# Two fused transformer blocks: the late modulation sums in four column quarters, and weight-slot signals carried by the next projection's first product

## The chip, the cores and the metric

The kernel runs on one core of one Trainium2 chip. The metric is the device time of one execution in microseconds (us); less is better. Five engines run side by side, each with its own order of instructions, and meet through semaphores: TensorE (PE, matrix products; its loads of the stationary operand are listed as PEld), VectorE (DVE), ScalarE (ACT), GpSimd (POOL) and SyncE (SP), which issues most of the loads from memory.

## The reference

Two transformer blocks run one after the other on 512 tokens of width 1024, all in fp32. In short:

```python
mod = silu(c) @ ada_w + ada_b                  # 6 x 1024 values
sh1, sc1, g1, sh2, sc2, g2 = split(mod, 6)
h = rms_norm(x, ln1_g) * (1 + sc1) + sh1
x = x + g1 * (concat(nsa_mixer(h @ w_in), moba_mixer(h @ w_in)) @ w_out)
h = rms_norm(x, ln2_g) * (1 + sc2) + sh2
x = x + g2 * sparse_moe(h)                     # 32 experts, 4 for each token
# second block
z = rms_norm(x, norm_w_2) @ w_in_2
x = x + concat(diff_attention(z), retention(z)) @ w_out_2
```

What matters here is `mod`: a row of 1024 values times a 1024 x 6144 matrix. Its first two sixths (sh1, sc1) are needed at the start. The other four (g1, sh2, sc2, g2) are first needed after the MoBA attention, at the first output projection. Each of the 24 chunks of `ada_w` holds 256 of the 6144 columns; a group of four chunks is one sixth.

## The kernel before

**Stages.** In order: loads, early modulation and first norm; the NSA projection (11 jobs) and NSA attention; the MoBA projection (12 jobs, numbered 0 to 11) and MoBA attention; the first output projection; the router; the experts, whose weights (384 loads of 1 MB) stream through a ring in on-chip memory; then the second block: the projection for differential attention (16 jobs) and that attention, the retention projection (12 jobs) and retention, and the second output projection.

**The ring.** Weights arrive in chunks of 1024 x 256 in twelve slots. SyncE issues the loads in one fixed order; ahead of each it waits until the slot's last content has been read, by `slot_used` where TensorE reads it (and by `ada_read` where VectorE does). TensorE adds one to `slot_used` with `slots_read`: a product of the identity's first 32 columns with two of its columns, written to a corner of a bank that nobody reads.

**A projection.** `pe_project` runs the jobs. A "T" job is eight products of a 128x128 weight tile with 512 tokens; a "V" job is sixteen products of 128 tokens with 256 columns. An fp32 product is two instructions in the profile. Ahead of job n TensorE waits for its chunk, and for the bank, which VectorE frees with `z_free`. A job whose result is normed by head ("norm") has a second part: ScalarE squares the result, TensorE forms the head means (L412) after the second product of the *next* job (in a "V" job after half of it), ScalarE takes the inverse root (L541, L542), and VectorE refines the root and multiplies (`refine_root_of`, L508 to L511, then L565). MoBA jobs 0 to 7 are normed T jobs, jobs 8 to 11 plain V jobs, which VectorE copies (L555). When the last job of a chunk has been issued, `slots_read` follows, and then whatever `after` holds for that job.

**Late modulation.** The chunks 8 to 23 of `ada_w` are summed on VectorE: `modulate_part` multiplies one 128-row part of a chunk by a value of silu(c) for each partition and adds it to `ada_sum[ch]` (L686 for the first part, L689 for the other seven), adding one to `ada_done`. The chunks 8 to 15 are done so during the NSA attention. For 16 to 23 `some_parts` does eight parts, one chunk, behind each of MoBA jobs 0 to 7 on VectorE, after the job's norm. What is left is the sum over the 128 partitions: `modulate` on TensorE multiplies each half of `ada_sum[ch]`, as the stationary operand, by a column of ones (L1413), which gives one column of `mod` in bank 5. `MOD_AFTER` puts it into the MoBA projection: sixteen such products after job 1 (chunks 8 to 15), two after each of jobs 2 to 9, where the step after job n needs the parts that VectorE does behind job n-2. At the projection's end VectorE adds the bias to 32 columns at once (L1956) and forms `a2` (L1957).

**Early modulation.** The first eight chunks go another way from the start (`modulate_rows`, L1424): the value is spread over 32 stationary columns, and four products write four 32-partition quarters of a bank. VectorE copies the rows (`early_sums`, L1821), `modulate_turned` (L1432) transposes them in two 128x128 pieces, and `early_mod` (L1826) picks one column of each quarter and adds the bias.

Of the kernel before, what the change touches and what calls it, by code (L numbers as in the profile page):

```python
# [12 lines left out]
P = 128  # L13
# [61 lines left out]
def two_block_layer(nc, x, vec_rows_in, misc_in, ada_w, w_in, nsa_cmp_pos, nsa_cmp_w1, nsa_cmp_w2, w_out, router_w,  # L75
# [12 lines left out]
    with ExitStack() as ctx:  # L88
# [316 lines left out]
        def pe_project(pe, jobs, h0=None, after={}, half={}):  # L405

            def mean(j):

                pe.wait_ge(z_sq, j["norm_at"] + 1)
                if j["norm_at"] >= 2:  # L410
                    pe.wait_ge(z_free, n_done_before(ALL_JOBS, j["norm_at"] - 2))
                pe.matmul(mean_bank(j)[:, :], head_mean[:, :], sq[j["norm_at"] % 2], start=True, stop=True)\  # L412
                  .then_inc(z_mean, 1)

            def gates(j):

                pe.wait_ge(gate_ok, 1)
                for i in range(NT):
                    mm = pe.matmul(z_bank(j)[:, 24 * i:24 * i + 24], gate_part[:, i * P:(i + 1) * P], fold[:, 0:24],
                                   start=True, stop=True)  # L420
                mm.then_inc(z_done, 1)
            waiting, folding = [], []
            first = next(j for j in jobs if j["kind"] == "T")
            for j in jobs:
                if j["at"] >= 3:
                    pe.wait_ge(z_free, j["at"] - 2)
                if j["name"]:
                    arrived(pe, j["name"], j["part"])
                if j["name"] == "q_nsa":
                    pe.wait_ge(q_in, 16 * 6)  # L430
                z = z_bank(j)
                if j["kind"] == "T":
                    for k in range(ND):
                        if j is first and h0 is not None:
                            pe.wait_ge(h_ok, h0 + k + 1)
                        w = chunk(j["name"], j["part"])[:, k, j["col"]:j["col"] + P]
                        mm = pe.matmul(z[:, :], w, hT[:, k, :], start=(k == 0), stop=(k == ND - 1))  # L437
                        if k == 1 and waiting:
                            mean(waiting.pop())
                        if k == 3 and folding:  # L440
                            gates(folding.pop())
                elif j["kind"] == "V":
                    wd = j["width"]
                    x = h_raw if j["how"] == "root" else hT
                    if j is da_values[0]:
                        pe.wait_ge(hs_ok, 3 * ND)
                    for n in range(S // wd):
                        for k in range(ND):
                            i = j["i0"] + n
                            mm = pe.matmul(z[:, n * wd:(n + 1) * wd], x[:, k, i * P:(i + 1) * P],  # L450
                                           chunk(j["name"], j["part"])[:, k, j["col"]:j["col"] + wd],
                                           start=(k == 0), stop=(k == ND - 1))
                        if n == 0 and waiting:
                            mean(waiting.pop())
                        if n == 0 and j["at"] in half:
                            half[j["at"]]()
                else:
                    pe.wait_ge(gate_in, 17)
                    for k in range(ND):
                        c = k % 4  # L460
                        mm = pe.matmul(z[32 * c:32 * (c + 1), :], gate_all[:, 24 * k:24 * k + 32], hT[:, k, :],
                                       start=(k < 4), stop=(k >= 4))
                    mm.then_inc(gate_t, 1)
                    if waiting:
                        mean(waiting.pop())
                    folding.append(j)
                if j["kind"] != "G":
                    mm.then_inc(z_done, 1)
                if j["last_of_chunk"]:
                    slots_read(pe)  # L470
                if j["how"] == "norm":
                    waiting.append(j)
                if j["at"] in after:
                    after[j["at"]]()
            if waiting:
                mean(waiting.pop())

        def slots_read(pe, n=1):

            pe.matmul(bank[7][0:32, 510:512], ident[:, 0:32], ident[:, 0:2], start=True, stop=True,  # L480
                      skip_group_check=True).then_inc(slot_used, n)
# [168 lines left out]
        def act_attend(act, steps):  # L650
# [16 lines left out]
            for st in steps[-2:]:  # L667
# [3 lines left out]
        EARLY_DVE = EARLY - len(ADA_PE)  # L671
        PARTS_A_JOB = 8


        MOD_AFTER = {n: [ADA_DVE[m] for m in range(EARLY_DVE, len(ADA_DVE))
                         if max(1, m - EARLY_DVE - O_NSA // ND + 2) == n] for n in range(1, 12)}
        MOD_AFTER = {n: parts for n, parts in MOD_AFTER.items() if parts}

        def modulate_part(dve, m):

            ch, k = ADA_DVE[m // ND], m % ND
# [161 lines left out]
        def pe_out(pe, r, name, res0):  # L843
            for t in range(0 if r else ND):
                if t >= 2:
                    pe.wait_ge(mixT_ok, t - 1)
                for i in range(NT):
                    mm = pe.transpose(bank[t % 2][:, i * P:(i + 1) * P], omix[:, i, t * P:(t + 1) * P], ident[:, :])
                mm.then_inc(mixT_t, 1)
            pe.wait_ge(mixT_ok, ND * (r + 1))  # L850
            for n in range(ND):
                if n % 2 == 0:
                    arrived(pe, name, n // 2)
                if n >= 3:
                    pe.wait_ge(res_ok, res0 + n - 2)
                for k in range(ND):
                    mm = pe.matmul(bank[2 + n % 3][:, :], chunk(name, n // 2)[:, k, P * (n % 2):P * (n % 2) + P],  # L857
                                   hT[:, k, :], start=(k == 0), stop=(k == ND - 1))
                    if r == 0 and k == ND // 2 and n in (ND - 3, ND - 1):
                        route_part(pe, range(4) if n < ND - 1 else range(4, ND - 1))  # L860
                mm.then_inc(out_t, 1)
                if r == 1 and n >= 2:
                    result_rows(pe, n - 2)
                if n % 2:
                    slots_read(pe)

        def route_part(pe, tiles):

# [530 lines left out]
        def _(pe):  # L1399
# [6 lines left out]
                                  ident[0:CMP_L // 2, 0:CMP_L // 2])  # L1406
            mm.then_inc(vec_t, 1)
            pe.wait_ge(vec_ok, 1)
            def modulate(parts):
                for ch in parts:  # L1410
                    pe.wait_ge(ada_done, (ADA_DVE.index(ch) + 1) * ND)
                    for m in (2 * ch, 2 * ch + 1):
                        mm = pe.matmul(bank[5][:, m:m + 1], ada_sum[ch][:, P * (m % 2):P * (m % 2) + P], ones[:, 0:1],  # L1413
                                       start=True, stop=True)
                mm.then_inc(mod_a, 1)

            def modulate_rows(ch):

                arrived(pe, "ada", ch)
                w = chunk("ada", ch).rearrange("p k c -> p (k c)").rearrange("p (k c n) -> p k c n", k=2, c=4)  # L1420
                for k in range(2):
                    r = 2 * (ch % 4) + k
                    for c in range(4):
                        mm = pe.matmul(bank[6 + ch // 4][QUAD * c:QUAD * (c + 1), 0:SW],  # L1424
                                       vecs[:, 80 + r:81 + r].to_broadcast([P, QUAD]), w[:, k, c, :], start=(r == 0),
                                       stop=(r == ND - 1))
                mm.then_inc(slot_used, 1)
# [76 lines left out]
            for g in range(2):  # L1504
                pe.wait_ge(c_ac, 5 + g)
                for i in range(NT):
                    mm = pe.matmul(bank[CMP_BANK[i]][:, SW * g:SW * g + SW], cmp_pT[:, g, P * i:P * i + P],
                                   vc_diag[:, g, :], start=True, stop=True)
                    if g == 1:
# [3 lines left out]
            pe.wait_ge(t_ok, O_NSA)  # L1513
            pe.wait_ge(o_acc, O_NSA)
            pe_project(pe, moba_jobs,
                       after={moba_jobs[n]["at"]: lambda parts=parts: modulate(parts) for n, parts in MOD_AFTER.items()})
            pe.wait_ge(z_free, moba_jobs[-1]["at"] + 1)
            pe_attend(pe, moba_steps)
            pe.wait_ge(o_acc, O_MOBA)
# [271 lines left out]
        def _(dve):  # L1791
# [158 lines left out]
            def some_parts(first):  # L1950
                for m in range(first, min(first + PARTS_A_JOB, len(ADA_DVE) * ND)):
                    modulate_part(dve, m)
            dve_project(dve, link, moba_jobs,
                        {j["at"]: lambda n=n: some_parts(EARLY_DVE * ND + O_NSA + PARTS_A_JOB * n) for n, j in enumerate(moba_jobs)})
            dve.wait_ge(mod_a, len(MOD_AFTER))
            link(dve.tensor_tensor(mod[:, 16:48], bank[5][:, 16:48], vecs[:, 16:48], ALU.add))  # L1956
            dve.scalar_tensor_tensor(out=a2, in0=mod[:, 32:40], scalar=1.0, in1=vecs[:, 56:64],  # L1957
                                     op0=ALU.add, op1=ALU.mult).then_inc(mod_ok, 1)
            dve.wait_ge(mod_ok, 2)
            dve_attend(dve, link, moba_steps)  # L1960
            def router_weights():
# [397 lines left out]
```

## Time and profile before

| | |
|---|---|
| three runs | 1900.96, 1905.12, 1905.35 us (median 1905.12) |
| profiled execution | 1898.13 us, its span 1896.2 us |
| TensorE busy | 1795.2 us, 95% |
| VectorE busy | 686.3 us, 36% |
| ScalarE busy | 388.5 us, 20% |
| read from memory | 481.08 MB |
| mean granted clock of TensorE | 0.985 |

The span is from the first to the last instruction of the program. Busy time is the union of an engine's instructions; matrix products are pipelined and their ends are modelled, so a busy TensorE can still be slowed by its clock. The granted clock is a share of full speed: 1.0 is 2.4 GHz and 0.5 is 1.2 GHz.

### The profile page before, as it was taken

What the parts mean: (1) busy time and instruction counts of PE and PEld (TensorE: products, weight loads), DVE (VectorE), ACT (ScalarE), POOL (GpSimd) and SP (SyncE); (2) the same over time, 40 slices, a digit from 0 to 9 for tenths busy, and PEclk for the clock granted to TensorE, in tenths of its full rate; (3) what the DMA queues carried; (4) which work ended last, traced back from release to release, by engine and by line L of the source; (5) the groups of instructions that cost most, each with busy time, mean ns of one, the idle gap of its engine ahead of it and who ended that gap; (6) DMA issues with size and microseconds to landing.
All of it is one profiled execution on the core that took longest, in us unless ns stands there. A gap on an engine that the chain in (4) does not pass through costs nothing.

```text
span 1896.2 us, 32235 instructions
## 1 busy us (share of the span) xinstructions
PE 1795.2 (95%) x13254; PEld 844.1 (45%) x13254; DVE 686.3 (36%) x1747; ACT 388.5 (20%) x910; POOL 139.2 (7%) x209
## 2 busy tenths in 40 slices
PE   5999999999999999999999989999999889989999
PEld 3567657746333332333233323333333274656854
DVE  3469775513223222232322213231313143296140
ACT  2127521602111111111111111011111022261110
POOL 2020000000010011001101101011010100000000
PEclk9999999997999999999999999999999999999999
DMA  9912231422999999999999999999999792100001
GB/s 322 296 45 90 90 107 47 185 78 100 338 386 395 402 405 400 405 387 401 399 402 401 401 404 399 405 390 388 406 402 414 291 309 67 45 1 1 1 0 45
DMA packets 133403, 495.25 MB, mean 261 GB/s; under 512 B 22587, under 2 KB 72677, under 8 KB 84104
## 3 DMA queue, kind: packets, MB, share of 16 engines
q1 hardware_dynamic: 116624, 466.91, 63.3%
q0 software_dynamic: 11264, 19.27, 4.3%
q10 hardware_dynamic: 5368, 7.00, 1.0%
q8 instruction: 106, 1.74, 0.4%
q14 instruction: 41, 0.34, 0.1%
HBM read 481.08 MB, written 17.43 MB: 263 GB/s over the span
## 4 chain that ended last, share of the span: by engine, by line
PE 69%; DMA 20%; DVE 7%; issue 2%; ACT 1%; SPq 1%; POOL 0%; ACTq 0%; DVEq 0%; POOLq 0%
PE bank L1593 22%; DMA ring<-in_exp_w_dram 18%; PE bank L1616 11%; PE bank L437 10%; PE bank L450 8%; PE bank L857 6%; DVE arena L720 2%; PE bank L639 1%; DVE arena L689 1%; DVE arena L805 1%; PE bank L1581 1%; PE bank L412 1%; DMA arena<-in_x_dram 1%; SPq L990 1%; PE bank L1566 1%
## 5 line engine op out<-in xcount | busy, mean ns | idle before, releaser
L1593 PE MATMUL bank<-ring,arena 128*32 128x512 f32 x5568 | 638.1, 599 | 28.4 <-DMA ring<-in_exp_w_dram 19.2
L1593 PEld LDWEIGHTS bank<-ring,arena 128*32 128x32 f32 x5568 | 170.2, 110 | 381.6 <-issue 329.9
L1616 PE MATMUL bank<-ring,arena 128*32 128x512 f32 (+1 forms) x3392 | 309.6, 518 | 16.9 <-DMA ring<-in_exp_w_dram 15.6
L1616 PEld LDWEIGHTS bank<-ring,arena 128*32 128x32 f32 x3392 | 109.7, 110 | 219.1 <-issue 172.5
L437 PE MATMUL bank<-hT,ring 128*128 128x512 f32 x448 | 201.5, 600 | 2.0 <-ACT hT L840 1.1
L1298 ACT ACTIVATE arena<-bank,mod,small 128x96 f32<-128x96 f32 (+2 forms) x256 | 87.4, 423 | 545.2 <-PE bank L1581 545.2
L2060 DVE COPY arena<-bank 128x8 f32<-128x8 f32 (+1 forms) x32 | 5.3, 164 | 363.1 <-PE bank L1566 353.2
L437 PEld LDWEIGHTS bank<-hT,ring 128*128 128x128 f32 x448 | 84.1, 191 | 101.3 <-issue 98.5
L450 PE MATMUL bank<-ring,hT 128*128 128x256 f32 (+1 forms) x640 | 128.2, 360 | 0.0
L2074 DVE TENSOR_TENSOR arena<-bank,arena 128x512 f32<-128x512 f32 x87 | 54.9, 683 | 189.1 <-PE bank L1593 189.1
L450 PEld LDWEIGHTS bank<-ring,hT 128*128 128x128 f32 x640 | 111.4, 190 | 15.2 <-issue 2.4
L857 PE MATMUL bank<-hT,ring 128*128 128x512 f32 x256 | 114.7, 603 | 1.4 <-ACT hT L904 0.7
L1152 POOL DMA_INDIRECT expert_sums<-arena,dst_r x50 | 78.2, 1563 | 437.9 <-issue 391.6
L2093 DVE STREAM_TRANSPOSE arena<-arena 128x768 f32<-128x768 f32 (+2 forms) x32 | 28.9, 904 | 140.7 <-PE bank L1616 140.6
L1143 POOL DMA_INDIRECT arena<-h_rows,src_i x32 | 32.4, 1013 | 578.7 <-PE bank L1581 467.2
L857 PEld LDWEIGHTS bank<-hT,ring 128*128 128x128 f32 x256 | 48.2, 193 | 58.8 <-issue 56.9
L639 PE MATMUL bank<-arena 128*128 128x128 f32 x480 | 72.0, 283 | 0.4
L1313 ACT ACTIVATE arena<-bank,arena 128x512 f32<-128x512 f32 (+1 forms) x52 | 29.4, 607 | 208.4 <-PE bank L1616 208.4
L639 PEld LDWEIGHTS bank<-arena 128*128 128x128 f32 x480 | 62.0, 194 | 4.7 <-ACT arena L657 3.4
L665 ACT ACTIVATE arena<-arena,mn 128x128 f32<-128x128 f32 (+3 forms) x96 | 53.8, 560 | 49.6 <-DVE mn L720 47.6
L1304 ACT ACTIVATE arena<-arena 128x768 f32<-128x768 f32 (+2 forms) x32 | 25.1, 784 | 148.5 <-DVE arena L2077 148.5
L689 DVE SCALAR_TENSOR_TENSOR arena<-ring,vecs,arena 128x256 f32<-128x256 f32 x112 | 54.0, 482 | 2.0
(405 smaller groups left out, 1517.6 us busy)
## 6 DMA issues: line engine op xcount, KB each, us to landing
ring<-in_exp_w_dram SPq DMA_DIRECT2D x384, 1024.0 KB, 27.5
ring<-in_ada_w_dram SPq DMA_DIRECT2D x24, 1024.0 KB, 11.8
ring<-in_w_in_dram SPq DMA_DIRECT2D x23, 1024.0 KB, 11.9
ring<-in_w_out_dram SPq DMA_DIRECT2D x8, 1024.0 KB, 5.1
arena<-in_x_dram ACTq DMA_DIRECT2D x1, 2048.0 KB, 17.2
ring<-in_w_in_dram SPq DMA_DIRECT2D x8, 256.0 KB, 5.1
expert_sums<-arena POOLq DMA_DIRECT2D x4, 512.0 KB, 4.2
h_rows<-arena ACTq DMA_DIRECT2D x4, 512.0 KB, 2.6
```

The costliest lines, as they stand in the source:

```text
L437: mm = pe.matmul(z[:, :], w, hT[:, k, :], start=(k == 0), stop=(k == ND - 1))
L450: mm = pe.matmul(z[:, n * wd:(n + 1) * wd], x[:, k, i * P:(i + 1) * P], chunk(j["name"], j["part"])[:, k, j["col"]:j["col"] + wd], start=( ...
L639: mm = pe.matmul(bank[6 + n % 2][:, 0:P], probT[n % 2][:, b * P:(b + 1) * P], st["v"](b), start=(b == 0), stop=(b == st["blocks"] - 1))
L665: act.activation(st["p"][:, 0:w], st["p"][:, 0:w], ACT.Exp, scale=-1.0, bias=mn[:, n % 4:n % 4 + 1], accum_out=ls[:, n % 4:n % 4 + 1]).the ...
L689: ins = dve.scalar_tensor_tensor(out=ada_sum[ch], in0=w, scalar=s, in1=ada_sum[ch], op0=ALU.mult, op1=ALU.add)
L720: dve.tensor_tensor_reduce(out=st["p"][:, 0:w], in0=bank[n % 3][:, 0:w], in1=st["bias"], scale=1.0, scalar=3e38, op0=ALU.add, op1=ALU.min, ...
L857: mm = pe.matmul(bank[2 + n % 3][:, :], chunk(name, n // 2)[:, k, P * (n % 2):P * (n % 2) + P], hT[:, k, :], start=(k == 0), stop=(k == ND ...
L1152: pool.indirect_dma_start(to, bass.IndirectOffsetOnAxis(index, 0), rows, None, bounds_check=limit, compute_op=ALU.add, oob_is_err=False).t ...
L1298: ins = act.activation(to[:, t, 0:rows], bank[6 + a][:, rows * k:rows * (k + 1)], ACT.Identity, scale=a2[:, t:t + 1], bias=mod[:, 24 + t:2 ...
L1593: mm = pe.matmul(bank[g][QUAD * c:QUAD * (c + 1), :].rearrange("p (h n) -> p h n", h=2), rowsT[:, k, QUAD * g:QUAD * (g + 1)], w[:, :, SW ...
L1616: mm = pe.matmul(bank[b][QUAD * c:QUAD * (c + 1), 0:width], rowsT[:, g, 2 * q + j, :], w[:, col:col + width], start=(q == 0 and j == 0), s ...
L2074: ins = dve.tensor_tensor(u_in[:, g, :], bank[g][:, :], b1_rows, ALU.add)
```

## The change

**Slot signals.** `slots_read` is no longer called after every chunk. The projection notes that a chunk has been read (`read.append(1)`), and the first product of the next job carries the increment of `slot_used`. The dummy product stays at the end of each projection and, in the NSA projection, where another step follows the job. `pe_out` does the same: the first product on a new chunk signals the one before, and one `slots_read` follows the loop.

**Late modulation.** The four groups g = 2 to 5 (chunks 4g to 4g+3) now go the way of the early ones. `modulation_sums(g)` on TensorE: four products with 32 columns of ones as the stationary operand, each with 256 columns of one chunk's `ada_sum`, into four quarters of bank 5. `modulation_row(g)` on VectorE copies these 128x256 values over `ada_sum[4g]`. `modulation_turned(g)` on TensorE transposes the two halves into bank 6. `modulation_column(g)` on VectorE picks a column of each quarter and adds the bias; group 4 also forms `a2`. `MOD_STEPS` says after which MoBA job each step stands: TensorE runs its step after the job's products, VectorE its counterpart after the job's norm and the job's eight parts.

```diff
             for j in jobs:
...
                         mm = pe.matmul(z[:, :], w, hT[:, k, :], start=(k == 0), stop=(k == ND - 1))
+                        if read:
+
+                            mm.then_inc(slot_used, read.pop())
...
                 if j["last_of_chunk"]:
-                    slots_read(pe)
+                    if j is jobs[-1] or (jobs is nsa_jobs and j["at"] in after):
+                        slots_read(pe)
+                    else:
+                        read.append(1)
...
-        MOD_AFTER = {n: [ADA_DVE[m] for m in range(EARLY_DVE, len(ADA_DVE))
-                         if max(1, m - EARLY_DVE - O_NSA // ND + 2) == n] for n in range(1, 12)}
-        MOD_AFTER = {n: parts for n, parts in MOD_AFTER.items() if parts}
-
+        MOD_STEPS = {1: [("sums", 2)], 2: [("turned", 2), ("sums", 3)], 3: [("turned", 3)], 6: [("sums", 4)],
+                     7: [("turned", 4)], 9: [("sums", 5)], 10: [("turned", 5)]}
...
                 for k in range(ND):
                     mm = pe.matmul(bank[2 + n % 3][:, :], chunk(name, n // 2)[:, k, P * (n % 2):P * (n % 2) + P],
                                    hT[:, k, :], start=(k == 0), stop=(k == ND - 1))
+                    if k == 0 and n and n % 2 == 0:
+                        mm.then_inc(slot_used, 1)
...
-                if n % 2:
-                    slots_read(pe)
+            slots_read(pe)
...
-            def modulate(parts):
-                for ch in parts:
-                    pe.wait_ge(ada_done, (ADA_DVE.index(ch) + 1) * ND)
-                    for m in (2 * ch, 2 * ch + 1):
-                        mm = pe.matmul(bank[5][:, m:m + 1], ada_sum[ch][:, P * (m % 2):P * (m % 2) + P], ones[:, 0:1],
-                                       start=True, stop=True)
+            def modulation_sums(g):
+
+                pe.wait_ge(ada_done, (ADA_DVE.index(4 * g + 3) + 1) * ND)
+                for c in range(4):
+                    mm = pe.matmul(bank[5][QUAD * c:QUAD * (c + 1), 0:SW], ones[:, 0:QUAD], ada_sum[4 * g + c], start=True,
+                                   stop=True)
                 mm.then_inc(mod_a, 1)
 
+            def modulation_turned(g):
+                pe.wait_ge(ada_sb, g + 1)
+                for j in range(2):
+                    mm = pe.transpose(bank[6][:, P * j:P * (j + 1)], ada_sum[4 * g][:, P * j:P * (j + 1)], ident[:, :])
+                mm.then_inc(ada_t, 1)
+
+            def modulation_steps(n):
+                for step, g in MOD_STEPS[n]:
+                    (modulation_sums if step == "sums" else modulation_turned)(g)
...
             pe_project(pe, moba_jobs,
-                       after={moba_jobs[n]["at"]: lambda parts=parts: modulate(parts) for n, parts in MOD_AFTER.items()})
+                       after={moba_jobs[n]["at"]: lambda n=n: modulation_steps(n) for n in MOD_STEPS})
...
-            dve_project(dve, link, moba_jobs,
-                        {j["at"]: lambda n=n: some_parts(EARLY_DVE * ND + O_NSA + PARTS_A_JOB * n) for n, j in enumerate(moba_jobs)})
-            dve.wait_ge(mod_a, len(MOD_AFTER))
-            link(dve.tensor_tensor(mod[:, 16:48], bank[5][:, 16:48], vecs[:, 16:48], ALU.add))
-            dve.scalar_tensor_tensor(out=a2, in0=mod[:, 32:40], scalar=1.0, in1=vecs[:, 56:64],
-                                     op0=ALU.add, op1=ALU.mult).then_inc(mod_ok, 1)
+            def modulation_row(g):
+                dve.wait_ge(mod_a, g - 1)
+                dve.tensor_copy(ada_sum[4 * g], bank[5][:, 0:SW]).then_inc(ada_sb, 1)
+
+            def modulation_column(g):
+                dve.wait_ge(ada_t, g + 1)
+                z = bank[6][:, 0:SW].rearrange("p (j c r) -> p c j r", j=2, c=4)[:, :, :, 0]
+                ins = dve.tensor_tensor(mod[:, ND * g:ND * (g + 1)].rearrange("p (c j) -> p c j", j=2), z,
+                                        vecs[:, ND * g:ND * (g + 1)].rearrange("p (c j) -> p c j", j=2), ALU.add)
...
+            def beside(n):
+                some_parts(EARLY_DVE * ND + O_NSA + PARTS_A_JOB * n)
+                for step, g in MOD_STEPS.get(n, []):
+                    (modulation_row if step == "sums" else modulation_column)(g)
+            dve_project(dve, link, moba_jobs, {j["at"]: lambda n=n: beside(n) for n, j in enumerate(moba_jobs)})
```

The V and gate branches of `pe_project` take the same two lines behind their first product.

## Rows read from the trace of the kernel before

**Rows 1.** The page, its first line: span and instructions.
```profile
span 1896.2 us, 32235 instructions
```

**Rows 2.** The page, chain of work that ended last, by engine.
```profile
PE 69%; DMA 20%; DVE 7%; issue 2%; ACT 1%; SPq 1%; POOL 0%; ACTq 0%; DVEq 0%; POOLq 0%
```

**Rows 3.** Timeline of TensorE, MoBA projection: start, length, line, shape, instructions merged, idle before.
```profile
236.15 1.02 PE L412 MATMUL bank<-arena,head_mean 128*128 128x512 f32 x2
...
242.40 3.82 PE L1413 MATMUL bank<-ones,arena 128*128 128x1 f32 x32
246.08 3.57 PE L437 MATMUL bank<-hT,ring 128*128 128x512 f32 x4
249.49 1.02 PE L412 MATMUL bank<-arena,head_mean 128*128 128x512 f32 x2
...
255.50 0.50 PE L1413 MATMUL bank<-ones,arena 128*128 128x1 f32 x4
255.86 1.96 PE L437 MATMUL bank<-hT,ring 128*128 128x512 f32 x4
257.66 1.02 PE L412 MATMUL bank<-arena,head_mean 128*128 128x512 f32 x2
...
263.76 0.22 PE L480 MATMUL bank<-ident 128*32 128x2 f32 x2
...
266.18 1.02 PE L412 MATMUL bank<-arena,head_mean 128*128 128x512 f32 x2
...
313.06 0.22 PE L480 MATMUL bank<-ident 128*32 128x2 f32 x2
```

**Rows 4.** Timeline of VectorE, MoBA projection.
```profile
255.61 3.61 DVE L689 SCALAR_TENSOR_TENSOR arena<-ring,vecs,arena 128x256 f32<-128x256 f32 x7
260.10 0.69 DVE L508 TENSOR_TENSOR arena<-arena 128x512 f32<-128x512 f32 x1 [0.88 <-ACT arena L542]
...
263.79 3.61 DVE L689 SCALAR_TENSOR_TENSOR arena<-ring,vecs,arena 128x256 f32<-128x256 f32 x7
...
307.43 3.61 DVE L689 SCALAR_TENSOR_TENSOR arena<-ring,vecs,arena 128x256 f32<-128x256 f32 x7
```

**Rows 5.** The line of the slot signal: durations in ns, first and last start.
```profile
L480 PE MATMUL bank<-ident x66: 171/182/192, 50.0 to 1890.3; 128*32 128x2 f32 x66
```

**Rows 6.** Timeline of TensorE, projection for differential attention: three head means.
```profile
1583.34 1.02 PE L412 MATMUL bank<-arena,head_mean 128*128 128x512 f32 x2
...
1591.07 1.02 PE L412 MATMUL bank<-arena,head_mean 128*128 128x512 f32 x2
...
1599.14 1.02 PE L412 MATMUL bank<-arena,head_mean 128*128 128x512 f32 x2
```

**Rows 7.** Windows: stretch, its length, busy time by engine, PEclk (granted clock), DMA.
```profile
246.00:249.40 3.40, 3.40 (x6) 1.57 (x6) 0.00 (x0) 0.00 (x0) 0.00 (x0) 0.51 0.94 298
1826.06:1828.41 2.35, 0.00 (x1) 0.00 (x0) 1.66 (x3) 1.96 (x5) 0.00 (x0) 1.00 0.00 0
1829.70:1833.10 3.40, 3.35 (x4) 1.51 (x5) 0.00 (x0) 0.00 (x1) 0.00 (x0) 0.50 0.00 0
1530.30:1532.00 1.70, 0.01 (x2) 0.03 (x1) 1.65 (x7) 1.53 (x3) 0.83 (x1) 1.00 1.10 348
1532.00:1539.00 7.00, 7.00 (x32) 5.96 (x32) 0.49 (x4) 1.93 (x4) 0.06 (x1) 1.00 1.10 348
```

**Rows 8.** Timeline, early modulation.
```profile
25.14 4.09 PE L1424 MATMUL bank<-ring,vecs 128*32 128x256 f32 x72
...
28.87 0.42 DVE L1821 COPY arena<-bank 128x256 f32<-128x256 f32 x1 [1.63 <-PE bank L1424]
29.59 0.44 PE L1432 MATMUL bank<-ident,arena 128*128 128x128 f32 x2
29.96 1.07 PE L1424 MATMUL bank<-ring,vecs 128*32 128x256 f32 x16
30.07 0.17 DVE L1826 TENSOR_TENSOR mod<-bank,vecs 128x8 f32<-128x8 f32 x1 [0.78 <-PE bank L1432]
```

More of the change, by code:

```diff
@@ L421, in gates @@
                 mm.then_inc(z_done, 1)
-            waiting, folding = [], []
+            waiting, folding, read = [], [], []
             first = next(j for j in jobs if j["kind"] == "T")
@@ L452, in pe_project @@
                                            start=(k == 0), stop=(k == ND - 1))
+                            if read:
+                                mm.then_inc(slot_used, read.pop())
                         if n == 0 and waiting:
@@ L462, in pe_project @@
                                        start=(k < 4), stop=(k >= 4))
+                        if read:
+                            mm.then_inc(slot_used, read.pop())
                     mm.then_inc(gate_t, 1)
@@ L1952, in some_parts @@
                     modulate_part(dve, m)
-            dve_project(dve, link, moba_jobs,
-                        {j["at"]: lambda n=n: some_parts(EARLY_DVE * ND + O_NSA + PARTS_A_JOB * n) for n, j in enumerate(moba_jobs)})
-            dve.wait_ge(mod_a, len(MOD_AFTER))
-            link(dve.tensor_tensor(mod[:, 16:48], bank[5][:, 16:48], vecs[:, 16:48], ALU.add))
-            dve.scalar_tensor_tensor(out=a2, in0=mod[:, 32:40], scalar=1.0, in1=vecs[:, 56:64],
-                                     op0=ALU.add, op1=ALU.mult).then_inc(mod_ok, 1)
+            def modulation_row(g):
[6 more added lines that the diff above has]
+                                        vecs[:, ND * g:ND * (g + 1)].rearrange("p (c j) -> p c j", j=2), ALU.add)
+                if g == 4:
+                    link(ins)
+                    ins = dve.scalar_tensor_tensor(out=a2, in0=mod[:, 32:40], scalar=1.0, in1=vecs[:, 56:64],
+                                                   op0=ALU.add, op1=ALU.mult)
+                if g == 5:
+                    ins.then_inc(mod_ok, 1)
+                else:
+                    link(ins)
+            def beside(n):
[3 more added lines that the diff above has]
+            dve_project(dve, link, moba_jobs, {j["at"]: lambda n=n: beside(n) for n, j in enumerate(moba_jobs)})
             dve.wait_ge(mod_ok, 2)
```

## The prediction, before the result was known

> **What bounds the kernel now.** I read the page first, then its chain of work that ended last, then the timelines of TensorE and VectorE through the stages that the change touches, and last the granted clock beside idle gaps.
>
> The span is 1896.2 us [rows 1] and the profiled execution took 1898.13 us. In the chain of work that ended last [rows 2] TensorE holds 69%, DMA 20% and VectorE 7%. The DMA share is the experts' stage, which the change leaves alone. That stage starts when the router has finished, and everything ahead of the router, and all of the second block behind the experts, is a row of TensorE work with short hand-offs. So microseconds won or lost on TensorE in the projections pass to the end one for one; I found no load there that the change could make late.
>
> The MoBA projection is where most of the change lies. TensorE has no gap in it [rows 3]; the reader should see one product following another, with the two kinds of small step that the change rewrites (the slot signal L480 and the modulation sums L1413) standing in that row. VectorE runs beside it and lags: it finishes the eight modulation parts after a job several microseconds after TensorE has begun the job after next [rows 3, 4]. That lag is the centre of this prediction.
>
> **Slot signals.** L480 has 66 instructions [rows 5], two for each fp32 product, so 33 calls. The new code keeps eight: three in the NSA projection (jobs 5 and 8 have a step after them, and the last job), one each at the end of the other three projections, and one at the end of each output projection. 25 go. The price of one is the difference of two periods, from one head mean (L412) to the next. In the differential-attention projection 1583.34 to 1591.07 is 7.73 us without a chunk's end and 1591.07 to 1599.14 is 8.07 with one [rows 6]; in MoBA 249.49 to 257.66 is 8.17 and 257.66 to 266.18 is 8.52 [rows 3]. So 0.35 us, and 25 x 0.35 = 8.75 us go. The bound from the other side: 8.05, if the two in NSA are swallowed by later waits there. The increment itself moves to a product that runs anyway; products that carry z_done or out_t today sit in the same periods, so I price it at nothing. What becomes later is the slot's release, by a first product or, where TensorE then waits, by that wait; behind it on SyncE stand loads of later chunks and of the first expert. TensorE waits for no load in these rows [rows 3, 6], so a release later by a few microseconds costs nothing unless a load there is nearly just in time.
>
> **The modulation sums removed.** The step after job 1 has 32 instructions and takes from 242.40 to 246.08, 3.68 us [rows 3]. The four product instructions between it and the next mean then take 246.08 to 249.49, 3.41 us, where the same four take 255.86 to 257.66, 1.80 us [rows 3]. In that stretch the granted clock is 0.51, so the lower level of 1.2 GHz [rows 7]; what ran before it was the long group of one-column products. From mean to mean, 236.15 to 249.49 is 13.34 us; less 7.73 for a bare job and 0.35 for the slot, this step costs 5.26 us, 1.61 of it the clock. The eight later steps cost 8.17 - 7.73 = 0.44 us each, 3.52 together. Removed: 8.78 us.
>
> **The sums and transposes added.** A group of four products in column quarters is eight instructions. The early modulation rows run the same form at 4.09 us for 72 instructions [rows 8], 57 ns each, so 0.45 for a group in a long row of them. A lone group has a start and an end; I take 0.55, with 0.45 and 0.9 (twice) as bounds. Four groups: 2.2 us. Two transposes took from 29.59 to 29.96, 0.37 us [rows 8]; four times that is 1.5 us. VectorE's row copies and column sums (0.42 and 0.17 us) [rows 8] lie beside TensorE work, but for the waits below; the one sum at the projection's end that they replace lay beside the wait for the attention's first score.
>
> **The waits added.** This is the step that decides. The schedule asks for the transposes one job after the sums. In VectorE's order the row copy of a job comes after that job's norm and after eight modulation parts. The old steps asked, after job n, for the parts beside job n-2. The new transposes after jobs 2, 3 and 7 ask for work that comes after the parts beside jobs 1, 2 and 6.
>
> What the trace shows for these: TensorE ends job 2 at 255.50, and VectorE's parts beside job 1 run from 255.61 for 3.61 us, so to 259.22: 3.7 us late. TensorE ends job 3 at 263.76, and the parts beside job 2 end at 263.79 + 3.61 = 267.40: 3.6 us late [rows 3, 4]. The lag can't shrink when TensorE comes earlier. The norm of job n waits for its mean, and TensorE forms that mean inside job n+1, so VectorE's chain is tied to that job's start. From job 3's start at 255.86 the root refinement begins 4.24 us later (260.10) and the parts end 11.54 us later, against 7.73 for TensorE's own job.
>
> To the 3.7 comes the copy and its hand-off: from the copy's start to the first transpose was 28.87 to 29.59, 0.72 us [rows 8]. So the first and third wait are about 4.4 us each. The second has the column sum of the group before ahead of its copy, 0.17 us and a link: 4.7. Together 13.5 us. VectorE's own new waits, for sums and transposes, find them done, since TensorE is a job ahead. Behind the waiting transpose stand, in TensorE's order, the next sums and the whole next job with its mean; for that mean wait ScalarE's root and VectorE's norm, so the delay isn't made up. The sums after jobs 6 and 9 wait for nothing: the second, the tighter one, needs the parts that end at 307.43 + 3.61 = 311.04, and TensorE ends job 9 at 313.06 [rows 3, 4]. The last transposes, after job 10, follow a copy with no parts ahead of it. Bounds for the waits: 10.9 (three times 3.64, a copy and hand-off at nothing) and 14.5 (another 0.3 for each hand-off).
>
> **The clock after a wait.** TensorE idle from 1826.06 to 1828.41, 2.35 us, is followed from 1829.70 by a stretch of granted clock 0.50. An idle of 1.7 us at 1530.30 is followed by full clock [rows 7]. The three waits are longer than the longer of these, so I take one stretch at the lower level behind each, at the price measured above, 1.61 us: 4.8 us. Bounds: nothing, if the clock stays, and 9.7 if two such stretches follow each wait.
>
> The Trainium skill (TensorE: Matmul & The Clock Gate, HAM oscillation) speaks against a schedule of this kind: each wait between bursts of products drops the clock anew, and the price is paid every time. By its factor of one half the cold work counts double, which would give an estimate of three times the half of a 3.4 us stretch, 5.1 us, and a sum higher by 0.3. The row at 1829.70 [rows 7] agrees; no row here has a wait of 4.4 us amid products.
>
> **The sum.** Removed: 8.75 + 8.78 = 17.5. Added: 2.2 + 1.5 + 13.5 + 4.8 = 22.0. Net +4.5 us: 1898.13 becomes 1902.6. The median of the three runs shown, 1905.12, is 7.0 us above the profiled execution; on it the same change gives 1909.6 us, 0.24% more.
>
> **The rivals.**
>
> *The clock stays up after the waits.* For it: an idle of 1.7 us left it up [rows 7]. Against it: 2.35 us didn't. The sum is then 4.5 - 4.8 = -0.3 us, 1904.8: a tie.
>
> *The waits aren't there*, so the change is faster. Place: the transposes after jobs 2, 3 and 7. It would need VectorE to have the copy ready within 7.73 us of a job's start, and the rows give 11.54 before the copy begins; only if the parts came behind the copy, or the transposes a job later, would it decide. Then 17.5 removed stand against 3.7 added: -13.8 us, 1891.3.
>
> *The waits cost double in clock.* Two slow stretches behind each wait, as the waits are nearly twice the longest gap there [rows 7]: 4.8 us more, +9.3, 1914.4. Against it: behind the stretch at 246.00 the next period, 249.49 to 257.66, is as long as the later ones of its kind need at full speed [rows 3].
>
> *The slot signals save nothing*, if the first product of the next job hid the same load time. Then 8.75 us don't go, +13.3, 1918.4. Against it stand the periods in two stages, which differ by this amount and no other instruction.
>
> **How the numbers follow.** The forecast, waits with one slow stretch each, has 0.60 and lies at 1906 to 1913 by its own bounds. The clock staying up has 0.15, double clock 0.13, no waits 0.08, no saving from the signals 0.04. A measurement of this kernel can tell about 0.3%, 5.7 us, from no change. Faster by more than that: the case without waits, 0.08. Slower: the last two dear cases, 0.17, and the upper third of the forecast, 0.21, so 0.38. Within: 0.54. The range leaves out the case without waits and the dearest: from 1900.0 (clock up, waits at their lower bound, with the scatter of the runs) to 1915.5.
>
> **What would show each step.** Products of the slot signal: 16 instructions in place of 66. The period at a chunk's end in the differential-attention projection: 7.73 in place of 8.07. In the MoBA projection three idle gaps of 4 to 5 us on TensorE ahead of a pair of transposes, released by the copy on VectorE, and none elsewhere; four products at 128x32 in about half a microsecond; a granted clock near 0.5 for some 3.4 us behind each gap and none behind the first sums. The projection's own length, from the first mean to the last product, should grow by about 11 us, with 6 to 7 won back in the stages outside it. Wrong would be: no gaps (then the order on VectorE is not as I read it), gaps without a fall of the clock, or the later stages unchanged in length.

## The result, and the profile after

The changed kernel takes 1905.91 us (median of 20 runs, 1902.62 to 1908.9), the kernel before 1903.19 us (20 runs, 1899.27 to 1906.11). The ratio is 1.0016, 95% interval 1.0009 to 1.0023: 3.0 us longer, 1.7 to 4.4. The forecast was 4.5 us longer. Its absolute point, 1909.6, was reckoned from the median of three runs, 1905.12; the twenty runs have 1903.19.

The first lines of the page after:

```profile
span 1903.5 us, 32097 instructions
## 1 busy us (share of the span) xinstructions
PE 1787.6 (94%) x13180; PEld 837.3 (44%) x13180; DVE 689.0 (36%) x1754; ACT 388.5 (20%) x910; POOL 139.2 (7%) x209
```

TensorE is busy for 7.6 us less than before, in a span that is longer. Its busy time went down and its waiting went up. The timeline of TensorE in the MoBA projection shows where, beside [rows 3]:

```profile
230.24 8.82 PE L437 MATMUL bank<-hT,ring 128*128 128x512 f32 x20 [0.48 <-issue]
238.90 1.02 PE L412 MATMUL bank<-arena,head_mean 128*128 128x512 f32 x2
...
245.00 0.64 PE L1421 MATMUL bank<-arena,ones 128*32 128x256 f32 x8
245.57 1.98 PE L437 MATMUL bank<-hT,ring 128*128 128x512 f32 x4
247.39 1.02 PE L412 MATMUL bank<-arena,head_mean 128*128 128x512 f32 x2
...
257.75 0.44 PE L1428 MATMUL bank<-ident,arena 128*128 128x128 f32 x2 [4.20 <-DVE arena L1972]
258.12 0.87 PE L1421 MATMUL bank<-arena,ones 128*32 128x256 f32 x8
258.92 3.40 PE L437 MATMUL bank<-hT,ring 128*128 128x512 f32 x4
262.16 1.02 PE L412 MATMUL bank<-arena,head_mean 128*128 128x512 f32 x2
...
272.72 0.69 PE L1428 MATMUL bank<-ident,arena 128*128 128x128 f32 x2 [4.40 <-DVE arena L1972]
...
310.35 0.69 PE L1428 MATMUL bank<-ident,arena 128*128 128x128 f32 x2 [4.19 <-DVE arena L1972]
310.83 6.38 PE L453 MATMUL bank<-ring,hT 128*128 128x256 f32 x16
317.05 1.02 PE L412 MATMUL bank<-arena,head_mean 128*128 128x512 f32 x2
...
343.17 0.22 PE L490 MATMUL bank<-ident 128*32 128x2 f32 x2
```

L1421 are the new sums, L1428 the transposes. The brackets give the idle time ahead of a line and who ended it: three waits of 4.20, 4.40 and 4.19 us, each ended by L1972, the row copy on VectorE. The timeline of VectorE for the first and the second, beside [rows 4]:

```profile
253.51 3.61 DVE L696 SCALAR_TENSOR_TENSOR arena<-ring,vecs,arena 128x256 f32<-128x256 f32 x7
257.27 0.42 DVE L1972 COPY arena<-bank 128x256 f32<-128x256 f32 x1
...
268.29 3.61 DVE L696 SCALAR_TENSOR_TENSOR arena<-ring,vecs,arena 128x256 f32<-128x256 f32 x7
272.05 0.17 DVE L1977 TENSOR_TENSOR mod<-bank,vecs 128x8 f32<-128x8 f32 x1
272.25 0.42 DVE L1972 COPY arena<-bank 128x256 f32<-128x256 f32 x1
```

The copy stands behind the eight parts (the last seven are L696). TensorE had ended job 2 at 257.75 - 4.20 = 253.55. In the second group the column sum L1977 stands ahead of the copy too, which is the 0.2 us by which that wait is longer.

The windows over two of the waits and behind all three (stretch, its length, busy time of five engines, granted clock, DMA), beside [rows 7]:

```profile
258.40:261.80 3.40, 3.40 (x12) 1.32 (x5) 0.00 (x0) 0.00 (x0) 0.00 (x0) 0.50 0.00 0
268.33:272.72 4.39, 0.00 (x0) 0.00 (x0) 3.94 (x9) 0.60 (x1) 0.00 (x0) 0.92 0.00 0
272.72:275.40 2.68, 2.68 (x5) 1.50 (x6) 0.00 (x0) 0.00 (x0) 0.00 (x0) 0.50 0.00 0
306.16:310.35 4.19, 0.00 (x0) 0.00 (x0) 3.78 (x8) 0.60 (x1) 0.00 (x0) 0.91 0.00 0
310.35:316.40 6.05, 6.05 (x16) 4.88 (x17) 0.00 (x0) 0.00 (x0) 0.00 (x0) 0.50 0.01 3
```

Behind each wait the clock is at 1.2 GHz. The second and the third slow stretch begin inside the wait (0.92 and 0.91 over the waits), so part of each costs nothing. The third is the longest: the sixteen instructions of a V job take from 310.83 to the mean at 317.05, 6.22 us, where the same sixteen take 3.46 at full speed (307.64 to 311.10 in the kernel filled_wait below). Behind the first sums (245.57 to 247.39, 1.82 us for the four) the clock stays up, where it fell before [rows 3, 7].

The slot signal has 16 instructions, against [rows 5], and the head means in the projection for differential attention all follow at one distance, against [rows 6]:

```profile
L490 PE MATMUL bank<-ident x16: 171/182/192, 81.7 to 1897.6; 128*32 128x2 f32 x16
```

```profile
1595.67 1.02 PE L412 MATMUL bank<-arena,head_mean 128*128 128x512 f32 x2
...
1603.40 1.02 PE L412 MATMUL bank<-arena,head_mean 128*128 128x512 f32 x2
...
1611.12 1.02 PE L412 MATMUL bank<-arena,head_mean 128*128 128x512 f32 x2
```

7.73 and 7.72 us, with a chunk's end in one of them.

The projections outside the MoBA stage that the signals were to shorten, from first product to last slot signal in the two timelines of TensorE:

| projection | signals taken out | before, us | after, us | shorter by |
|---|---|---|---|---|
| first output | 3 | 440.01 - 379.50 = 60.51 | 453.15 - 393.70 = 59.45 | 1.06 |
| differential attention | 7 | 1657.96 - 1532.00 = 125.96 | 1668.88 - 1545.38 = 123.50 | 2.46 |
| retention | 5 | 1794.59 - 1709.92 = 84.67 | 1802.89 - 1719.97 = 82.92 | 1.75 |
| second output | 3 | 1890.21 - 1829.76 = 60.45 | 1897.53 - 1838.07 = 59.46 | 0.99 |

Together they are 6.26 us shorter for 18 signals, 0.35 us each, as forecast. The other two of the 20 outside the MoBA stage stood in the NSA projection, whose length differs between profiles of one kernel by more than they are worth (see the last experiment).

### The profile page after: what moved, and what is told of

Same layout as the page of the kernel before. It is cut to its first block, busy times and chain, and to the rows that moved or that the text cites. A ratio compares the mean times of both kernels' runs of the same rounds, so it can differ in the third digit from the quotient of the medians.

```text
span 1903.5 us, 32097 instructions
## 1 busy us (share of the span) xinstructions
PE 1787.6 (94%) x13180; PEld 837.3 (44%) x13180; DVE 689.0 (36%) x1754; ACT 388.5 (20%) x910; POOL 139.2 (7%) x209
## 3 DMA queue, kind: packets, MB, share of 16 engines
q8 instruction: 107, 1.75, 0.4%
## 4 chain that ended last, share of the span: by engine, by line
PE 67%; DMA 20%; DVE 9%; issue 2%; SPq 2%; ACT 1%; POOL 0%; ACTq 0%; DVEq 0%; POOLq 0%
PE bank L1610 22%; DMA ring<-in_exp_w_dram 18%; PE bank L1633 10%; PE bank L437 9%; PE bank L453 8%; PE bank L864 6%; DVE arena L696 2%; DVE arena L727 2%; PE bank L649 1%; DVE arena L812 1%; PE bank L412 1%; PE bank L1598 1%; DMA arena<-in_x_dram 1%; SPq L998 1%; PE bank L1583 1%
## 5 line engine op out<-in xcount | busy, mean ns | idle before, releaser
L1633 PE MATMUL bank<-ring,arena 128*32 128x512 f32 (+1 forms) x3392 | 308.0, 516 | 15.1 <-DMA ring<-in_exp_w_dram 13.9
L696 DVE SCALAR_TENSOR_TENSOR arena<-ring,vecs,arena 128x256 f32<-128x256 f32 x112 | 54.1, 483 | 2.0
```

Of the source, the lines that this page charges most:

```text
L696: ins = dve.scalar_tensor_tensor(out=ada_sum[ch], in0=w, scalar=s, in1=ada_sum[ch], op0=ALU.mult, op1=ALU.add)
L1633: mm = pe.matmul(bank[b][QUAD * c:QUAD * (c + 1), 0:width], rowsT[:, g, 2 * q + j, :], w[:, col:col + width], start=(q == 0 and j == 0), s ...
```

## The experiments

The theory: the signals give what they cost; the new modulation loses more than that, because its transposes ask for a copy that VectorE reaches only after eight parts, and because each of these waits drops the clock. Rivals: the signals give nothing; VectorE is the bound of the stage, so that the waits only show a time that is needed anyway; the clock has no price of its own.

Beside the times, the table gives the length of the MoBA projection in each profile: from the start of job 0's first product to the start of the slot signal behind job 11, in the timeline of TensorE. For the kernel before these two lines are:

```profile
227.49 8.82 PE L437 MATMUL bank<-hT,ring 128*128 128x512 f32 x20 [0.48 <-issue]
...
327.68 0.22 PE L480 MATMUL bank<-ident 128*32 128x2 f32 x2
```

| kernel | ratio to before, 95% interval | MoBA projection, us |
|---|---|---|
| before | 1 | 327.68 - 227.49 = 100.19 |
| the change | 1.0016 (1.0009 to 1.0023) | 343.17 - 230.24 = 112.93 |
| slots_only | 0.9947 (0.9934 to 0.9961) | 328.67 - 230.23 = 98.44 |
| mod_only | 1.0083 (1.0069 to 1.0097) | 346.48 - 232.40 = 114.08 |
| later_turn | 0.9942 (0.9929 to 0.9956) | 323.43 - 229.88 = 93.55 |
| filled_wait | 0.9992 (0.9983 to 1.0001) | 337.21 - 230.23 = 106.98 |
| copy_first | 0.9931 (0.9912 to 0.9949) | 323.35 - 228.81 = 94.54 |
| later_turn_b | 0.9921 (0.9902 to 0.9939) | 322.29 - 228.75 = 93.54 |
| slots_spread | 0.9933 (0.9915 to 0.9951) | 327.19 - 230.44 = 96.75 |

The four from slots_only to filled_wait ran on one chip beside the same runs of before (median 1901.55 us), the last three on another (1901.57 us).

**Signals alone** (slots_only): the diff's lines on `read` and `slot_used`, in the kernel before; `modulate` and `MOD_AFTER` stay.

> The kernel before with the new slot signals alone; the modulation as before. Theory (each removed signal frees 0.35 us on the path that sets the end): 25 x 0.35 = 8.75 us less than before, ratio near 0.995, and the periods at a chunk's end in the projection for differential attention 7.73 us in place of 8.07. Rival (the signal hides behind the next load, or the late release costs as much): no change, ratio 1.000. Signals passed on only behind the experts: 4.2 to 5 us less.

Measured: 1891.2 us, 10.1 us less than before (7.4 to 12.5). The interval holds 8.75 and excludes both rivals. The MoBA projection is 100.19 - 98.44 = 1.75 us shorter, which is five signals at 0.35.

**Modulation alone** (mod_only):

```diff
-                    if j is jobs[-1] or (jobs is nsa_jobs and j["at"] in after):
-                        slots_read(pe)
-                    else:
-                        read.append(1)
+                    slots_read(pe)
```

and `slots_read` after every second column block of `pe_out` again.

> The changed kernel with the old slot signals back; the new modulation stays. Theory: the measured change of 3 us plus the 8.75 us that the signals no longer give, so about 11.7 us more than before, ratio near 1.006, with the three idle gaps of 4.2 to 4.4 us in the MoBA projection unchanged. Rival (the signals give nothing): 3 us more than before, ratio 1.0016.

Measured: 1917.13 us, 15.8 us more than before (13.1 to 18.4), far from the rival's 3. The theory's 11.7 lies below the interval: a miss in size. The theory had added 8.75 to the 3.0 us measured for the whole, while the projection alone is 114.08 - 100.19 = 13.9 us longer here. The two halves measured apart, -10.1 and +15.8, give +5.7, against 3.0 for the whole; the intervals overlap. The waits are there as in the change. The timeline of TensorE, mod_only:

```profile
249.60 1.02 PE L412 MATMUL bank<-arena,head_mean 128*128 128x512 f32 x2
...
259.96 0.69 PE L1424 MATMUL bank<-ident,arena 128*128 128x128 f32 x2 [4.19 <-DVE arena L1968]
...
265.07 1.02 PE L412 MATMUL bank<-arena,head_mean 128*128 128x512 f32 x2
...
275.63 0.69 PE L1424 MATMUL bank<-ident,arena 128*128 128x128 f32 x2 [4.24 <-DVE arena L1968]
...
313.74 0.69 PE L1424 MATMUL bank<-ident,arena 128*128 128x128 f32 x2 [4.04 <-DVE arena L1968]
```

The mean granted clock is 0.978 to 0.980 in its five runs, and 0.982 to 0.986 in the fifteen of before beside them.

**Transposes two jobs behind the sums** (later_turn, and later_turn_b, the same kernel on another chip):

```diff
-        MOD_STEPS = {1: [("sums", 2)], 2: [("turned", 2), ("sums", 3)], 3: [("turned", 3)], 6: [("sums", 4)],
-                     7: [("turned", 4)], 9: [("sums", 5)], 10: [("turned", 5)]}
+        MOD_STEPS = {1: [("sums", 2)], 3: [("turned", 2), ("sums", 3)], 5: [("turned", 3)], 6: [("sums", 4)],
+                     8: [("turned", 4)], 9: [("sums", 5)], 10: [("turned", 5)]}
```

> The changed kernel with the transposes two jobs behind their sums (after jobs 3, 5, 8 and 10 in place of 2, 3, 7 and 10; the sums of group 3 move to job 3, behind the transposes of group 2). The same work. Theory (the copy is asked for before VectorE has reached it): the three gaps vanish, and with them the slow stretches of the clock; 12.8 us of waits and some 5 us of clock less than the changed kernel, about 13 us less than before, ratio near 0.993. Rival (the gaps only show a time that is needed anyway, VectorE being the bound of this stage): TensorE waits elsewhere, for the banks, and the time stays near the changed kernel's, ratio 1.0016.

> The kernel with the later transposes a second time, beside the slot signals with the old sums, to see what the new modulation is worth without its waits. Theory (from the lengths of the MoBA projection, 93.6 against 98.5 us): 4.9 us less than the slot signals alone, so some 13 to 14 us under before, ratio 0.993. Rival (the first timing, which saw 1.2 us between them): 10 to 11 us under before, ratio 0.9945.

Measured: 1890.03 us, 11.0 us less than before (8.4 to 13.5), and on the second chip 1888.09, 15.0 less (11.6 to 18.6). The 13 us of the theory lie in both intervals; the second leaves out the 10 to 11 of later_turn_b's rival. The rival in which VectorE is the bound falls: the same instructions on the same engines, in a projection 19.4 us shorter than the change's. The timeline of TensorE, later_turn:

```profile
260.77 0.38 PE L1428 MATMUL bank<-ident,arena 128*128 128x128 f32 x2
261.08 0.64 PE L1421 MATMUL bank<-arena,ones 128*32 128x256 f32 x8
...
271.19 1.02 PE L412 MATMUL bank<-arena,head_mean 128*128 128x512 f32 x2
...
277.20 0.38 PE L1428 MATMUL bank<-ident,arena 128*128 128x128 f32 x2
...
279.14 1.02 PE L412 MATMUL bank<-arena,head_mean 128*128 128x512 f32 x2
...
287.63 1.02 PE L412 MATMUL bank<-arena,head_mean 128*128 128x512 f32 x2
```

No bracket: nothing waits. The three means also price the small steps. A bare job is 7.73 us; 271.19 to 279.14 is 7.95, so a pair of transposes costs 0.22; 279.14 to 287.63 is 8.49, so a group of sums costs 0.76.

**Waits filled with products** (filled_wait). The kernel does extra work that nobody reads:

```diff
             def modulation_turned(g):
+                for n in range(0 if g == 5 else 4):
+                    pe.matmul(bank[7][:, :], ident[:, :], hT[:, n, :], start=True, stop=True)
                 pe.wait_ge(ada_sb, g + 1)
```

> The changed kernel with four products of the identity with 512 columns, 0.86 us each, ahead of the transposes of groups 2 to 4, into a bank that nobody reads until the attention overwrites it. TensorE works through 3.4 of the 4.2 to 4.4 us of each wait; the wait itself stays. Theory (a slow stretch of the clock behind each wait has its own price): the clock stays at full speed there, and the time falls 5 to 6 us under the changed kernel's, 2 to 3 us under before. Rival (the clock has no price beside the wait): the same as the changed kernel, 3 us over before. Rival (the fill delays the transposes): 2 us more than the changed kernel.

Measured: 1900.91 us, 1.5 us less than before (3.2 less to 0.2 more). Against the change that is 1.0016 - 0.9992 = 0.0024 of 1902 us, 4.6 us less, with twelve products more to run. The two were timed apart, each beside the kernel before; with both intervals it is some 2.4 to 6.7 us. The timeline of TensorE and the window over the first wait:

```profile
253.39 3.60 PE L1427 MATMUL bank<-hT,ident 128*128 128x512 f32 x8
257.75 0.44 PE L1430 MATMUL bank<-ident,arena 128*128 128x128 f32 x2 [0.76 <-DVE arena L1974]
258.11 0.64 PE L1421 MATMUL bank<-arena,ones 128*32 128x256 f32 x8
258.68 1.98 PE L437 MATMUL bank<-hT,ring 128*128 128x512 f32 x4
260.50 1.02 PE L412 MATMUL bank<-arena,head_mean 128*128 128x512 f32 x2
...
307.64 3.62 PE L453 MATMUL bank<-ring,hT 128*128 128x256 f32 x16
311.10 1.02 PE L412 MATMUL bank<-arena,head_mean 128*128 128x512 f32 x2
```

```profile
253.30:262.00 8.70, 7.94 (x27) 3.31 (x26) 4.00 (x9) 1.03 (x2) 0.00 (x0) 1.00 0.09 29
```

The transposes start at 257.75, as in the change, so VectorE's copy comes no earlier. But the clock is 1.00, the sums take 0.57 to the next product in place of 0.80, and the four instructions after them 1.82 us in place of 3.24. Over the projection that is 112.93 - 106.98 = 5.95 us. By the three periods from mean to mean around the waits it is 14.77 - 13.12 = 1.65, 13.89 - 12.56 = 1.33 and 17.06 - 14.10 = 2.96 us. The clock has a price beside the wait, and both rivals fall.

**Copy ahead of the parts** (copy_first):

```diff
             def beside(n):
-                some_parts(EARLY_DVE * ND + O_NSA + PARTS_A_JOB * n)
                 for step, g in MOD_STEPS.get(n, []):
                     (modulation_row if step == "sums" else modulation_column)(g)
+                some_parts(EARLY_DVE * ND + O_NSA + PARTS_A_JOB * n)
```

> The changed kernel with the order on VectorE turned round: behind each MoBA job the copy or column sum of the modulation comes first, then the eight parts. TensorE's order stays, with its transposes after jobs 2, 3, 7 and 10. Theory (the waits are the parts that stand ahead of the copy): each of the three gaps shrinks from 4.2 to 4.4 us to 0.6 to 0.9 us, the clock stays up, and the MoBA projection goes from 113.0 to about 96 us; the time lies 8 to 11 us under before, ratio near 0.995. Rival (VectorE is the bound and the wait only moves to the parts): gaps of the same sum elsewhere, the time near the changed kernel's, ratio 1.0016.

Measured: 1888.69 us, 13.1 us less than before (9.7 to 16.7). TensorE's order is that of the change, with its early transposes. Its timeline:

```profile
252.18 0.44 PE L1428 MATMUL bank<-ident,arena 128*128 128x128 f32 x2
...
261.36 0.44 PE L1428 MATMUL bank<-ident,arena 128*128 128x128 f32 x2 [0.25 <-DVE arena L1972]
...
293.51 0.44 PE L1428 MATMUL bank<-ident,arena 128*128 128x128 f32 x2
```

One short wait of 0.25 us is left, less than the 0.6 to 0.9 expected for each. The projection takes 94.54 us where about 96 were expected, 1.0 us more than in later_turn_b on the same chip. So it is the parts ahead of the copy that TensorE waited for.

**Old sums spread** (slots_spread): the signals alone, and the sixteen products after job 1 spread over jobs 1 to 8.

```diff
-                         if max(1, m - EARLY_DVE - O_NSA // ND + 2) == n] for n in range(1, 12)}
+                         if (m + 1 if m < 8 else m - 6) == n] for n in range(1, 12)}
```

> The kernel before with the new slot signals and the old modulation products, the sixteen products after MoBA job 1 spread over jobs 1 to 8, two more after each; the same work. Theory (the long group of one-column products is what the clock fell behind): no slow stretch near the start of the MoBA projection, which takes about 97 us in place of 98.5; 1.6 us less than with the slot signals alone. Rival (the clock falls there whatever stands there): 98.5 us again.

Measured: 1889.91 us, 12.7 us less than before (9.3 to 16.2). The projection is 98.44 - 96.75 = 1.69 us shorter than with the signals alone; by the times of two chips such a difference isn't resolved. The windows, first of slots_only behind its long group, then of slots_spread over its first steps:

```profile
248.60:252.00 3.40, 3.40 (x5) 1.34 (x5) 0.02 (x1) 0.00 (x0) 0.00 (x0) 0.50 0.14 34
```

```profile
245.00:262.00 17.00, 17.00 (x51) 8.28 (x49) 14.01 (x27) 3.83 (x6) 0.00 (x0) 1.00 0.38 125
```

Over the place where the slow stretch was, and on to the third step, the clock is 1.00. The slow stretch belongs to the long group of one-column products, not to the place.

**The kernel before, once more** (before_again).

> The kernel before, unchanged, for a second profile. Theory (its first profile was a short one: no slow stretch of the clock in the NSA stage, where the changed kernel's profile has two): the stretch from the first NSA product to the first MoBA product takes 194 to 196 us in place of 191.4, with one or two slow stretches in it. Rival (the change itself made that stage longer): 191.4 us again.

Measured: one run, 1907.05 us, its span 1905.2. The windows over the NSA projection, of the first profile and of this one:

```profile
36.10:129.40 93.30, 91.47 (x441) 54.45 (x441) 47.41 (x118) 20.89 (x34) 13.46 (x88) 1.00 0.67 192
```

```profile
36.20:134.50 98.30, 96.47 (x440) 56.93 (x441) 46.84 (x117) 20.32 (x33) 13.67 (x88) 0.95 0.64 183
```

The same code took 5.0 us longer there, at a mean granted clock of 0.95. To the first MoBA product it is 232.67 - 36.18 = 196.5 us, just over what was expected, against 191.4. The MoBA projection is the same to 0.01 us (332.87 - 232.67 = 100.20). In the profile of the change this stage has 96.0 us, which lies between the two, so such differences need no change in the code. Whether the change also alters the stage by a little isn't shown.

## Why the prediction held

*The bound.* TensorE's row sets the time in the projections, and what is won there arrives at the end: the signals alone gave 10.1 us (7.4 to 12.5) where 8.75 were forecast.

*The signals.* Right, 1.75 us for the five of the MoBA projection in slots_only and 6.26 for 18 of the others, with one flaw in the term. Where a group of sums stands right behind a signal, the signal costs next to nothing: mod_only's first step is 8.54 us from mean to mean (241.06 to 249.60), with a signal and sums, and the change's 8.49 (238.90 to 247.39), with sums alone. Two of the 25 stand so; that is 0.6 us too much.

*The old sums.* 5.26 us for the first step held, the clock in it included: spreading the products gave 1.69 us where 1.61 were taken.

*Sums and transposes.* The sums were mis-sized, 0.76 us in place of 0.55, within their bounds; the transposes too, 0.22 in place of 0.37. Together 3.9 us in place of 3.7.

*The waits.* The deciding step was right in place, number and cause. Size: 4.20 + 4.40 + 4.19 = 12.8 us in place of 13.5; from the end of the parts to the first transpose it was 257.75 - 257.12 = 0.63 us where 0.7 were taken.

*The clock.* Right in kind. The price by the lengths of one pair of profiles is 5.95 us, by the times 4.6; 4.8 were taken, 1.61 for each wait. The rival in which the clock stays up falls by the windows, and by the change against before: 3.0 us (1.7 to 4.4) where it has -0.3. The absolute time alone wouldn't have told them apart: 1905.91 is nearer to this rival's 1904.8 than to 1909.6, and just under the forecast's own 1906 to 1913. The rival with double clock came true in part: behind the third wait the price was 2.96 us. In mod_only the first wait shows the like, 265.07 - 249.60 = 15.47 us from mean to mean, 2.35 over filled_wait. How long the slow stretch is behind a given wait, the prediction couldn't say and the runs don't settle. The rival without waits falls by the timeline, but the prediction named the cure with it: a copy ahead of the parts, or transposes a job later. Both were run and took the time well under before, as worked out there (11.0, 15.0 and 13.1 us, against 13.8).

*The sum.* The MoBA projection was to grow by 22.0 - 8.78 - 5 x 0.35 = 11.5 us and grew by 12.7. With the measured terms the same sum gives 12.8 + 5.95 + 3.9 - 8.78 - (1.75 - 0.6) = 12.7. Outside it 20 x 0.35 = 7.0 us were to be won, and the four projections of the table gave 6.26. The stages that were priced thus give 12.74 - 6.26 = 6.5 us, and the times say 3.0 (1.7 to 4.4).

By these profiles the difference lies in stages that the prediction doesn't price. Against both profiles of before, the MoBA attention is 1.3 us shorter in the change's profile and the differential attention 0.9. The two profiles of later_turn and later_turn_b, one kernel, differ by nearly as much there (51.80 and 50.53 us; 51.66 and 51.07). From the first NSA product to the last slot signal, without the NSA projection, the router and the experts, the profile of the change is then 4.4 us longer than either of before. The NSA projection, from first product to last signal, adds 2.7 us against the first of them (95.94 and 93.23) and takes 2.3 off against the second (98.27). So 3.0 us is within what single profiles can say; that it came as near to 4.5 as it did is in part luck, since these stages had no term. What an average execution of each kernel takes in them, and how long its slow stretches behind the waits are, stays open.

A schedule that beats both kernels needs only other entries in `MOD_STEPS`: later_turn, 0.9942 and 0.9921 on two chips. Without its waits, what the new modulation is worth over the old sums spread is 96.75 - 93.55 = 3.2 us of the projection; by the times, 1889.91 against 1888.09, it isn't resolved.

## What to carry to other kernels

Busy time can fall and the time rise: the changed kernel took 7.6 us of busy time from the engine that sets its time and gave them back, and more, in three waits. When a step is split in two across engines, look up where the other engine's half stands in its own queue, and what stands ahead of it there; here eight unrelated instructions did, and either a job's distance or the other order cured it. Each of the three waits of 4.2 to 4.4 us on TensorE cost its length and then a slow stretch; those of 0.76 to 0.96 us that filled_wait has left cost their length alone.

## What the runs showed of the hardware

Twelve useless products in the waits made the kernel faster, by 4.6 us on times; with them the clock stayed at 2.4 GHz. The estimate from the Trainium skill (TensorE: Matmul & The Clock Gate, HAM oscillation) that the prediction quotes was 5.1 us for three waits, and 4.6 to 5.95 were measured. Its factor of one half agrees with the trace: at 0.50 TensorE worked for 3.40, 2.68 and 6.05 us in the windows behind the waits, the half of which is 6.07, against 5.95 measured. The estimate's one stretch for each wait does not: the third was far longer.

A long group of 32 one-column product instructions, without any gap on TensorE, was followed by a slow stretch just as an idle gap was: [rows 3, 7] before the change (0.51), and the window of slots_only above (0.50). With the same products spread there was none.

One profile of this kernel can be 9 us from the next (spans of 1896.2 and 1905.2 us for the same code); 5.0 us of that are one stage at a lower mean clock, while the MoBA projection repeated to 0.01 us. So the length of a stage tells more than the span.
